# Value products of two heads in turn, each on one half of the array's columns

## What was changed

The loop over heads becomes a loop over pairs of heads. Within a pair the matmuls of the two heads alternate block by block. Each takes the 64 features of its own head as the stationary operand and writes 64 partitions of its bank: 0 to 63 for an even head, 64 to 127 for an odd one. The semaphore is raised by 2 after each pair, where it was raised by 1 after each head.

```diff
         def values(v0):
-            for h in range(MH):
+            for pair_of in range(0, MH, 2):
                 for a in range(T):
-                    mm = pe.matmul(bank[4 + h][:, a * P:S], vgr[:, a, v0 + h // 2 * P:v0 + (h // 2 + 1) * P],
-                                   pair_rows(a, h), start=(a == 0), stop=(a == T - 1))
-                mm.then_inc(branch_ps.sem, 1)
+                    for h in (pair_of, pair_of + 1):
+                        mm = pe.matmul(bank[4 + h][head_rows(h), a * P:S], vgr[:, a, v0 + h * 64:v0 + (h + 1) * 64],
+                                       pair_rows(a, h), start=(a == 0), stop=(a == T - 1))
+                mm.then_inc(branch_ps.sem, 2)
```

## What the kernel has to compute

```python
# per head h, o has 512 x 64
scores = einsum('id,jd->ij', q_h, k_h) * decay_h      # causal, 512 x 512
o      = einsum('ij,jv->iv', scores, v_h)             # v_h: 512 x 64
y      = head_rmsnorm(o, gain) * silu(g)
...
x = x + concatenate([y_a, y_b, y_c], axis=-1) @ w_out[l]
```

## Where the time went without the edit

| | |
|---|---|
| median of 3 runs | 3785.07 us (3781.32 to 3787.12) |
| the profiled execution, its own time | 3785.83 us |
| span of the profiled execution | 3784.0 us |
| mean granted TensorE clock | 0.975 |
| TensorE busy (matmuls) | 3582.2 us, 95% |
| VectorE busy | 2052.9 us, 54% |
| ScalarE busy | 1012.5 us, 27% |
| GpSimd busy | 1927.8 us, 51% |
| chain that ended last | TensorE 64%, VectorE 20%, issue 8%, ScalarE 6% |

### One profiled run, no edit

The page is one execution under the profiler, slowest core; times in us unless marked ns, Lnnn a source line. Parts: engine busy times, 40 slices in busy tenths (PEclk is TensorE's granted clock), DMA queues, the critical chain, the costliest instruction groups (busy, mean ns, idle before and its releaser), DMA issues.

```text
span 3784.0 us, 44359 instructions
## 1 busy us (share of the span) xinstructions
PE 3582.2 (95%) x16768; PEld 2922.7 (77%) x16768; DVE 2052.9 (54%) x3091; ACT 1012.5 (27%) x1699; POOL 1927.8 (51%) x1177
## 2 busy tenths in 40 slices
PE   6999998989999999998999999898899999889998
PEld 5888776878888888876787888677788787778877
DVE  5552597636542554289645552266656437665641
ACT  2110146232110111035523110144323204432320
POOL 4666451436666666652253666522366662236664
PEclk9999998999999999998999999998999999899999
DMA  3333381313333333346141333353123235312322
GB/s 115 96 98 97 90 186 45 118 55 95 97 96 99 95 100 94 96 128 143 40 139 51 95 100 94 102 125 85 45 89 99 87 120 127 84 45 89 99 87 88
DMA packets 106829, 362.57 MB, mean 96 GB/s; under 512 B 14320, under 2 KB 14992, under 8 KB 106128
## 3 DMA queue, kind: packets, MB, share of 16 engines
q1 hardware_dynamic: 91792, 319.54, 27.5%
q0 software_dynamic: 8640, 31.46, 4.5%
q10 hardware_dynamic: 6208, 8.92, 0.9%
HBM read 317.40 MB, written 2.10 MB: 84 GB/s over the span
## 4 chain that ended last, share of the span: by engine, by line
PE 64%; DVE 20%; issue 8%; ACT 6%; DMA 1%; POOL 0%; DVEq 0%; ACTq 0%; SPq 0%; POOLq 0%
PE banks L555 21%; PE banks L556 20%; PE banks L557 20%; DVE diagonals L911 4%; DVE squares L915 1%; DVE bias L1571 1%; DVE conv_acc L1596 1%; DVE square_sum L675 1%; DVE diagonals L1596 1%; DVE best L1567 1%; ACT diagonals L880 1%; PE banks L1842 1%; DVE scaled L919 1%; DVE diagonals L907 1%; DMA w_raw<-mid 1%
## 5 line engine op out<-in xcount | busy, mean ns | idle before, releaser
L591 POOL CAST w_hi<-w_raw 128x1024 fp32r<-128x1024 f32 (+1 forms) x540 | 564.8, 1046 | 1480.7 <-PE banks L557 1367.2
L596 POOL TENSOR_TENSOR w_lo<-w_raw,w_hi 128x1024 fp32r<-128x1024 f32 (+1 forms) x508 | 1232.6, 2426 | 40.7
L555 PE MATMUL banks<-h_hi,w_hi 128*128 128x512 f32 x2928 | 1160.5, 396 | 51.9 <-DVE x L2503 19.4
L556 PE MATMUL banks<-h_lo,w_hi 128*128 128x512 f32 x2928 | 1146.7, 392 | 0.0
L557 PE MATMUL banks<-h_hi,w_lo 128*128 128x512 f32 x2928 | 1146.2, 391 | 0.0
L555 PEld LDWEIGHTS banks<-h_hi,w_hi 128*128 128x128 f32 x2928 | 554.0, 189 | 187.9 <-issue 33.7
L557 PEld LDWEIGHTS banks<-h_hi,w_lo 128*128 128x128 f32 x2928 | 553.9, 189 | 117.1
L556 PEld LDWEIGHTS banks<-h_lo,w_hi 128*128 128x128 f32 x2928 | 554.6, 189 | 111.7
L555 PE MATMUL banks<-act_hi,w_hi 128*128 128x512 f32 x1056 | 412.3, 390 | 8.5 <-DVE act_lo L921 8.5
L557 PE MATMUL banks<-act_hi,w_lo 128*128 128x512 f32 x1056 | 411.8, 390 | 0.0
L556 PE MATMUL banks<-act_lo,w_hi 128*128 128x512 f32 x1056 | 411.7, 390 | 0.0
(11 more groups left out here) (396 smaller groups left out, 4458.7 us busy)
## 6 DMA issues: line engine op xcount, KB each, us to landing
w_raw<-gu SPq DMA_DIRECT2D x176, 512.0 KB, 3.5
w_raw<-mid SPq DMA_DIRECT2D x120, 512.0 KB, 3.6
w_raw<-up SPq DMA_DIRECT2D x88, 512.0 KB, 3.5
w_raw<-dn SPq DMA_DIRECT2D x96, 448.0 KB, 3.3
w_raw<-mix SPq DMA_DIRECT2D x62, 512.0 KB, 3.5
w_lo<-w_raw POOLq DMA_DIRECT2D x50, 512.0 KB, 5.0
w_raw<-dn SPq DMA_DIRECT2D x48, 512.0 KB, 3.5
w_raw_third<-mid SPq DMA_DIRECT2D x10, 512.0 KB, 5.8
```

The lines of the kernel that those rows point to most:

```text
L555: pe.matmul(out, w_hi, m_hi, start=start, stop=False, skip_group_check=True)
L556: pe.matmul(out, w_hi, m_lo, start=False, stop=False, skip_group_check=True)
L591: g.tensor_copy(wh[:, ch.slot, 0:width], raw_tile(ch, width)).then_inc(Ring.hi[ch.slot], 1)
L596: eng.tensor_tensor(wl[:, ch.slot, 0:width], raw_tile(ch, width), f32(wh[:, ch.slot, 0:width]), ALU.subtract).then_inc(Ring.split[ch.slot], 1)
```

## On the chip

About level: a run takes 0.45% less time than it did.

| | before | after |
|---|---|---|
| median of 5 runs | 3785.07 us (3781.32 to 3791.39) | 3769.47 us (3763.84 to 3770.40) |
| ratio, 95% interval | | 0.9955 [0.9943, 0.9967] |
| span of the profiled execution | 3784.0 us | 3763.0 us |
| mean granted TensorE clock | 0.975 | 0.974 |
| one round of value products | 8.55 us | 4.45 us |

The kernel became 15.6 us faster in the medians. The head of the page after, for comparison with the table of before: TensorE's busy time fell by 17.7 us and that of its weight loads by 12.6 (2922.7 before); the other engines' stayed within 1 us.

What follows compares the result with a forecast made beforehand. The prediction took TensorE to bound the kernel where the change acts. Four rounds saving 3.5 us each, 14 us, with some tenths per layer perhaps given back, took about 3785 us to 3771 us, range 3765 to 3784 us.

Steps and rivals of the forecast that it cites:

- TensorE bounds this stage: Between a layer's two rounds TensorE is busy 57.39 of 59 us, so a saving there should shift everything behind it.
- The size of a round's saving: Each round of value products shrinks 1.7 times, 8.55 to 5.0 us, saving 3.5 us; four rounds 14 us, full overlap 17.
- What the joint signal gives back: Behind the first round ScalarE evicts two banks of 0.59 us instead of one; may cost some tenths of a microsecond per layer.
- The ways to the other side: Value products: no overlap, about 3785 us, or exposed weight loads, 3809 us; within 0.2% 0.2, slower by over 0.2% 0.07.
- products on all 128 rows would not overlap: Likeliest failure, in the value products: both halves use all 128 rows, time stays about 3785 us; within 0.2% had 0.2.
- weight loads would wait for the other half's running product: In the value products: 128 loads of 0.19 us, all exposed, add 24 us, giving 3809 us; slower by over 0.2% had 0.07.

## Review

### Why the prediction was right

It gave 3771 us in a range of 3765 to 3784; measured were 3769.47 us.

**The main cause.** The change makes the value products of two heads run at the same time, each on its own half of the array's columns (what the runs varied is the half of the output partitions that a product writes). A round of 32 recorded matmuls shrank from 8.55 to 4.45 us, and four rounds give 4 x 4.10 = 16.4 us; the medians differ by 15.6 us (ratio 0.9955 [0.9943, 0.9967]). With the heads alternating but every product kept at full width, the round stayed at 8.55 us and the kernel at 3784.5 us. With half-width products in alternation, but all in the same half, the round took 8.76 us and the kernel 3784.4 us. Only the placement in different halves, and with it the partitions that ScalarE copies from, separates that run from the change.

**TensorE bounds this stage, so a saving there moves all behind it.** Right. Between a layer's two rounds it was busy for 57.39 of 59 us before. With the change in the first round of each layer alone, the stretch up to the second round fell from 70.18 to 66.16 us and the total by 7.4 us (2.6 to 9.5). With the whole change each layer took 8.0 us less at full clock, and the medians fell by 15.6 us, so nearly all of it reached the end.

**The size of a round's saving.** This step was mis-sized. The prediction saw that four groups of rows gave 2.9 times the pace in the same profile (24 records of 128 columns in 0.88 us instead of 2.56), and took 1.7 times for two halves of columns: 5.0 us a round, 14 us in all. Measured were 8.55 / 4.45 = 1.92 times, so 16.4 us in all. The discount was taken as a factor and carried over to two without a reason. What the overlap loses is nearly a fixed sum. A round streams 10240 columns at 0.83 ns, 8.53 us; half of that is 4.27 us, and 4.45 were measured, so 0.2 us are lost. Half-width products all in one half lost a like 0.2 us (8.76 against 8.55 us of full width). The kernel before shows a fixed sum for its groups of rows too: 24 records took 0.88 us where a quarter of their streaming is 0.64, and 32 records took 1.10 us (2524.96 to 2526.06) where it is 0.85, so 0.24 and 0.25 us are lost.

```profile
2524.96 1.17 PE L1836 MATMUL banks<-qe,ke 32*128 32x128 f32 x32
2526.06 0.50 PE L555 MATMUL banks<-h_hi,w_hi 128*128 128x512 f32 x1
```

With that sum the estimate for two halves would have been 4.27 + 0.24 = 4.5 us a round and 16 us in all. The Trainium skill, "TensorEngine Tiling (Array Packing)", section "Theoretical Speedup", gives up to 2 times where one dimension is 64 or less. The trace agrees: 1.92.

**What the joint signal gives back.** That little is given back was right, but not for the reason given. The prediction let the joint signal of two heads cost some tenths of a microsecond per layer, since ScalarE has two banks left to copy behind the last product and the next group of products waits for them. The copies do end later, but the group does not: with the alternation and the joint signal alone it starts 1.55 us behind the round, as before, and with half-width products it starts 1.59 us behind it, whether the heads signal together or one by one. So the joint signal costs nothing that these traces show. The stretch from one round to the next did lose 0.2 us (it shrank by 3.91 us where the round shrank by 4.10). About half of that is the entry into the second half-width round, which starts 0.32 us after the start of the tile before it instead of 0.23; the rest is not assigned. The prediction had no term for this entry; that some tenths per layer are lost all the same is luck.

**The ways to the other side.** That products on all 128 rows would not overlap, or that weight loads would wait for the other half's running product, did not happen. Two 512-column records are in flight in the first 0.45 us of the round. And a round has 32 loads of 0.14 us, 4.4 us together; behind one another with the products they would make the round 8.7 us long, and it took 4.45.

### What to carry to other kernels

Where a stationary operand holds the features of two heads and half of the result is thrown away, give each product its own half of the output partitions and place neighbours in different halves; this nearly doubled the pace of those products here at the same number of instructions. Half-width products that all lay in one half gave nothing (8.76 us), and different halves with the heads one after the other gave only 38% of the gain (6.98 us), so the order of issue matters beside the placement. To forecast such an overlap from another one in the same trace, look for a sum lost per group of products before taking a factor. Judge it by the round's length in the timeline, since each record keeps its length when products overlap. A wait that the profile puts down to an engine is a cost only if it is longer than in the kernel before. And compare stretches at the same granted clock before trusting a difference of two spans.

### What the runs showed of the hardware that was not expected

A product can start in a free half ahead of products of the other half that stand before it in the queue. With half-width products and the heads in turn, the next head's 512-column product ran beside the earlier head's first 256-column record, while three records of the earlier head had not started; the heads started 1.56 us apart instead of 2.16, and the round took 6.98 us instead of 8.55. The Trainium skill, "TensorE: Matmul & The Clock Gate", section "Part 3: Packing small matmuls — row/col tiling", says that matmuls start and end strictly in program order. That run's starts do not follow it, and the measurement decides; ends are modelled in these profiles, so nothing is said of them. Where heads alternate, the first records of two heads start 0.01 us apart and their second records 0.48 us later, which looks like the same overtaking; but the trace does not name the heads of its records, so there it is not shown.

Going over to products of half width and back has a small price of its own, 8.76 us for a round where full width took 8.55, with all products in one half. The pace inside the round is the same (512-column records 0.43 us apart); the 0.2 us are at its ends, and another 0.1 us stands before it (the first product starts 0.32 us after the start of the tile before, not 0.23).
